# RWKV-7 recurrence of a diffusion step: inverse by doubling on full 128x128 tiles with turns, or on diagonal 64x64 blocks

## The chip, the cores and the metric

The kernel runs on one core of one Trainium2 chip, as one program. The metric is the time of the slowest core on the device, in microseconds; here that is the one core. Everything is fp32, and the program is written engine by engine: each engine has its own list of instructions, and semaphores order them.

## What is computed

One denoising step of a two-layer model on 256 tokens: s=0 is a prompt of 128, s=1 a sample of 128. Layer 0 has an RWKV-7 mixer (8 heads of 64, in both directions z) beside a convolution; layer 1 differential attention; each layer a mixture of experts. The change lies in the RWKV recurrence alone:

```python
def wkv_scan(r, w, k, v, kk, a, s0, reverse):
    def step(s, inp):
        r_t, w_t, k_t, v_t, kk_t, a_t = inp
        sa = jnp.einsum('bhvk,bhk->bhv', s, -kk_t)
        s = (s * w_t[:, :, None, :] + sa[..., None] * (kk_t * a_t)[:, :, None, :]
             + v_t[..., None] * k_t[:, :, None, :])
        return s, jnp.einsum('bhvk,bhk->bhv', s, r_t)
    xs = tuple(jnp.swapaxes(t, 0, 1) for t in (r, w, k, v, kk, a))
    s_fin, y = lax.scan(step, s0, xs, reverse=reverse)
```

The kernel doesn't step through 128 tokens. It forms the 128x128 products of the (decayed) operands of a head, masks them to a strict triangle L, and needs X = (I + L + L^2 + ...) rhs, that is the solution of a triangular system. The outputs are then products with X.

## The kernel before

The stage in question comes after the input projection and before the output projection of layer 0. There are eight units, UNITS = (s, z, q): four heads (i = 0 to 3) of one part s in one direction z. Every unit goes through these parts:

- **gram** (`wkv_gram`, L981, L990): products of the operands OPS, with 64 rows for each head, masked by VectorE into MAT (L2167); L once more the other way round, masked into LX (L2172).
- **rhs** (`wkv_rhs`, L1008, and L1010 for the start state S0 where s=1): the right-hand side, copied by ScalarE (L1661) beside L in LX.
- **levels 0 to 6** (`wkv_level`): LX holds for each head 192 columns, the current power of L (128) and the solution so far (64). Level j multiplies both by the transposed power: the power is squared, and the solution gets its product added. At levels 0 to 4 that is one 128x192 product a head (L1046); VectorE copies the power (L2187) and adds to the solution (L2188), for two heads at a time. Level 5 needs the solution alone (L1053, L2191) and forms one off-diagonal quarter of the next power (L1036, ScalarE L1681); level 6 multiplies that quarter (L1060, L2195).
- **turns 1 to 5** (`wkv_turn`): the transposed power that a level needs is made by four transposes on TensorE (the helper at L855) and two ScalarE copies into LT (the helper at L1525). They wait for the level before, and the level waits for them.
- **known and out** (`wkv_known` L1080, `wkv_start` L1069, `wkv_out` L1094): the outputs, accumulated in banks 6 and 7 of PSUM.

The order is fixed in the list WKV. A unit has ten steps; the next unit starts LAG = 5 steps after it, so in each step an old unit (its steps 5 to 9) and a new one (steps 0 to 4) take turns, by the table ORDER. Between them stands "fill": work of the layers' modulation that needs a weight chunk of 2 MB (`mod` L830, `fold` L843 and L855), and late in the stage pieces of the output projection (L900). All engines go through the same WKV, each doing its own part of a key; VectorE puts one or two taps of the convolution (L2089) behind each entry. TensorE's results go through six banks of PSUM in turn (class Banks): `wait_free` waits until the bank's last content was read, `wait_drained` until a result was copied out.

An fp32 matmul of the program stands in the profile as two MATMUL and two LDWEIGHTS records, a transpose as one of each.

## Time and profile before

| | |
|---|---|
| timed runs | 915.84 us median of 3 (915.27 to 916.16) |
| profiled execution, span from first to last instruction | 912.1 us |
| granted clock, mean over the span | 0.982 |
| TensorE busy (MATMUL records) | 832.8 us, 91% |
| VectorE busy | 508.0 us, 56% |
| ScalarE busy | 177.7 us, 19% |
| recurrence stage, from the first L981 to the last L1094 | 129.8 to 369.3 us |

The profiled execution is known by its span; the timed runs hold a few microseconds more around it. A MATMUL record's duration holds its way through the array, and the next record starts while it is still under way, so busy time is no measure of how much more the engine could do: one has to look at the distance from one start to the next. In a row of the timeline view, "0.97 ... x8" is the time from the first start to the last end of eight records.

### The profile page before, as it was taken

The page shows a single profiled execution, that of the slowest core. Times are in us where ns is not written, and L with a number is a line of the kernel's source. Part 1 is how long each engine was busy: PE and PEld are TensorE (multiplying, and loading weights), DVE is VectorE, ACT ScalarE, POOL GpSimd, SP SyncE. Part 2 cuts the span into 40 slices and gives each one's busy share as a digit, 9 for nine tenths or more (in the row PEclk, how much of TensorE's full clock was granted, in tenths as well). Part 3 has the DMA queues.
Part 4 walks back from the last instruction along what each step waited for, and adds up shares of the span by engine and source line. Part 5 has one row for each costly group of instructions (what it writes and reads, how often), then busy time and mean ns, then how long its engine had stood idle before and what let it go on. Part 6 is the DMA issues. An engine that isn't in the chain of part 4 may idle for free. (4 is left out here: it accounts for less than half of the span.)

```text
span 912.1 us, 14323 instructions
## 1 busy us (share of the span) xinstructions
PE 832.8 (91%) x5238; PEld 506.9 (56%) x5238; DVE 508.0 (56%) x1362; ACT 177.7 (19%) x513; POOL 40.9 (4%) x60
## 2 busy tenths in 40 slices
PE   3999998999999989998989989999879899988985
PEld 0687874767767776565433435444555654433431
DVE  1344588898874586678544336011275776433336
ACT  0125641222121221120100001110562201000000
POOL 1000051000000000000000001000000000000000
PEclk9999999999999999999999999999999999999998
DMA  9951259755454431259999998473200598799993
GB/s 366 408 212 70 93 201 397 281 192 206 167 198 176 186 123 47 70 209 399 390 423 393 374 418 295 156 276 137 93 1 1 224 364 335 299 421 422 389 417 122
DMA packets 29074, 226.91 MB, mean 249 GB/s; under 512 B 4104, under 2 KB 4520, under 8 KB 8032
## 3 DMA queue, kind: packets, MB, share of 16 engines
q1 hardware_dynamic: 25792, 216.68, 59.5%
q0 software_dynamic: 3232, 9.56, 3.3%
q8 instruction: 32, 0.52, 0.2%
q14 instruction: 18, 0.15, 0.0%
HBM read 286.75 MB, written 2.39 MB: 317 GB/s over the span
## 5 line engine op out<-in xcount | busy, mean ns | idle before, releaser
L1234 PE MATMUL ps<-arena 128*32 128x512 f32 x960 | 112.4, 615 | 20.6 <-DMA arena<-in_w_exp 19.2
L1234 PEld LDWEIGHTS ps<-arena 128*32 128x32 f32 x960 | 32.4, 113 | 96.8 <-issue 69.1
L939 PE MATMUL ps<-arena 128*128 128x256 f32 x368 | 81.6, 380 | 1.9 <-ACT arena L1533 1.9
L1525 ACT ACTIVATE arena<-ps 128x256 f32<-128x256 f32 (+1 forms) x106 | 41.7, 435 | 212.8 <-PE ps L855 134.6
L1391 PE MATMUL ps<-arena 128*128 128x512 f32 x192 | 83.0, 592 | 0.1
L939 PEld LDWEIGHTS ps<-arena 128*128 128x128 f32 x368 | 69.0, 189 | 14.5 <-ACT arena L1533 2.1
L855 PE MATMUL ps<-arena 128*128 128x128 f32 x432 | 62.2, 281 | 10.3 <-DVE arena L2688 4.7
L1046 PE MATMUL ps<-arena 128*128 128x192 f32 x320 | 65.3, 351 | 3.8 <-DVE arena L2105 1.6
L1046 PEld LDWEIGHTS ps<-arena 128*128 128x128 f32 x320 | 55.1, 200 | 19.3 <-issue 11.5
L855 PEld LDWEIGHTS ps<-arena 128*128 128x128 f32 x432 | 49.1, 144 | 29.7 <-DVE arena L2188 7.8
L830 PE MATMUL ps<-arena 128*32 128x512 f32 x384 | 51.9, 644 | 14.5 <-DMA arena<-in_cst 13.0
L1245 PEld LDWEIGHTS ps<-arena 128*128 128x128 f32 x480 | 55.0, 191 | 13.5 <-issue 10.4
L2412 DVE TENSOR_SCALAR arena<-arena 128x256 f32<-128x256 f32 x15 | 4.4, 295 | 104.1 <-ACT arena L1735 104.1
L1391 PEld LDWEIGHTS ps<-arena 128*128 128x128 f32 x192 | 36.1, 189 | 45.6 <-issue 45.6
L1245 PE MATMUL ps<-arena 128*128 128x128 f32 x480 | 57.9, 278 | 1.2 <-DVE arena L2389 1.2
L1265 PE MATMUL ps<-arena 128*32 128x512 f32 x480 | 54.6, 595 | 2.3 <-ACT arena L1739 2.3
L2089 DVE SCALAR_TENSOR_TENSOR arena<-arena 128x256 f32<-128x256 f32 x120 | 52.1, 477 | 0.1
L2187 DVE COPY arena<-ps 128x256 f32<-128x256 f32 x80 | 33.6, 420 | 24.5 <-PE ps L1046 24.3
L1273 PE MATMUL ps<-arena 128*128 128x512 f32 x104 | 47.0, 594 | 0.0
L2431 DVE TENSOR_TENSOR arena<-ps,arena 128x512 f32<-128x512 f32 x30 | 20.8, 694 | 36.8 <-PE ps L1265 36.3
L1735 ACT ACTIVATE arena<-ps 128x256 f32<-128x256 f32 x15 | 5.8, 386 | 178.2 <-PE ps L1234 178.2
L1265 PEld LDWEIGHTS ps<-arena 128*32 128x32 f32 x480 | 14.3, 109 | 38.2 <-issue 36.8
(387 smaller groups left out, 1097.5 us busy)
## 6 DMA issues: line engine op xcount, KB each, us to landing
arena<-in_w_exp SPq DMA_DIRECT2D x180, 1024.0 KB
arena<-in_mod_w SPq DMA_DIRECT2D x24, 2048.0 KB, 7.8
arena<-in_od_in_w SPq DMA_DIRECT2D x6, 2048.0 KB, 7.5
arena<-in_ev_in_w SPq DMA_DIRECT2D x5, 2048.0 KB, 28.8
arena<-in_ev_out_w SPq DMA_DIRECT2D x2, 2048.0 KB, 7.5
arena<-gate_rows POOLq DMA_DIRECT2D x8, 512.0 KB, 5.5
arena<-in_od_out_w SPq DMA_DIRECT2D x2, 2048.0 KB, 8.1
arena<-in_ln POOLq DMA_DIRECT2D x2, 1024.0 KB, 6.1
```

The source lines that it names most:

```text
L830: mm = pe.matmul(bank[q:q + 32, :], cond[:, k, :], w[:, k, :], start=(k < 4), stop=(k >= 4), skip_group_check=True)
L855: mm = pe.transpose(bank[:, n * P:(n + 1) * P], t, ident)
L939: mm = pe.matmul(bank[:, n * 256:n * 256 + 256], slot(("evin", i // 4))[:, k, (i % 4) * P:(i % 4 + 1) * P], hT[:, k, :], start=(k == 0), s ...
L1046: mm = pe.matmul(BK.bank(key)[:, (i % 2) * 192:(i % 2) * 192 + 192], lt[i], now[:, i, :], start=True, stop=True)
L1234: mm = pe.matmul(ps[32 * c:32 * c + 32, 6, :], xs[:, k, 32 * c:32 * c + 32], EW[:, c, k * 512:(k + 1) * 512], start=(k == 0), stop=(k == K ...
L1245: mm = pe.matmul(ps[:, 4 + k // 4, (k % 4) * P:(k % 4 + 1) * P], hb[:, s, k * P:(k + 1) * P], sel[:, s, :], start=(s == 0), stop=(s == 1))
L1265: mm = pe.matmul(ps[32 * c:32 * c + 32, 4 + half, :], tH[:, f * P + 32 * c:f * P + 32 * c + 32], w, start=(f == 0), stop=(f == 1), skip_gr ...
L1273: mm = pe.matmul(ps[:, 2 * s + half, :], tG[:, s * P:(s + 1) * P], ysb[s][:, half * 512:(half + 1) * 512], start=False, stop=False, skip_g ...
L1391: mm = pe.matmul(BK.bank(key), hT[:, k, s * T:(s + 1) * T], slot(("odin", c))[:, k, :], start=(k == 0), stop=(k == KT - 1))
L1525: BK.drained_by(A(out, take(key)[:, 0:n], ACT.Copy), key)
L2089: ins = STT(out, src, w, out, ALU.mult, ALU.add)
L2187: own.inc(V.tensor_copy(new[:, pair, 0:P], src[:, :, 0:P]))
```

## The change

The recurrence is done on the two diagonal 64x64 blocks of L instead of the 128x128 tile. `wkv_gram` is split into two entries, g0 and g1, of two heads each. `wkv_blocks` forms both blocks directly and in both orders (the power S_DN and its transpose S_TR), by 64x64 products, masked by one mask tile TRI that VectorE writes ahead of the stage. `wkv_level` squares the powers and the transposed powers as tiles ("D", copied out by ScalarE, `wkv_powers`, one copy for four heads), so there are no turns; the solution ("X", added by VectorE) is a second product. A tile is one head and one half of the rows, and its result stays in the same half: products of the upper half use rows 0 to 63 and columns 0 to 63 of the array, those of the lower half rows 64 to 127 and columns 64 to 127. `halves_of(z)` names the half that comes first in time early, the other late.

In the early half the solution starts from the right-hand side; in the late half it starts from the identity, copied in by ScalarE, so that six levels (0 to 5) end with the block's inverse, transposed. `wkv_late` then forms the late half's right-hand side (known part, S0 part for s=1, and the corner of L times the early solution), ScalarE copies it (U), `wkv_close` multiplies it by the inverse (T), and ScalarE copies the result. The taps behind "fill" are two only in two of five steps. The tables and helpers change with that.

```diff
-    STEPS = ["gram", "rhs"] + list(range(LEVELS)) + ["out"]
+    STEPS = ["g0", "g1", "L", "rhs"] + list(range(LEVELS)) + ["T", "out"]
...
     ORDER = [
-        [("new", "gram"), ("old", ("turn", 3)), "fill", ("old", 3)],
-        ["fill", ("old", ("turn", 4)), ("new", "rhs"), ("old", 4)],
-        [("new", 0), ("old", ("turn", 5)), "fill", ("old", 5)],
-        [("new", ("turn", 1)), "fill", ("new", 1), ("old", 6)],
-        [("new", ("turn", 2)), "fill", ("new", 2), ("old", "out")]]
+        [("new", "g0"), ("old", 3), ("new", "g1"), "fill"],
+        [("old", 4), ("new", "L"), ("new", "rhs"), "fill"],
+        [("old", 5), ("new", 0), "fill"],
+        [("old", 6), ("new", 1), "fill"],
+        [("old", "T"), ("new", 2), "fill", ("old", "out")]]
...
-            WKV.append(("conv", 2 if kind == "fill" else 1))
...
+            WKV.append(("conv", 2 if kind == "fill" and k % LAG in (2, 3) else 1))
...
+    S_TR, S_DN, S_X = slice(0, HD), slice(HD, P), slice(P, P + HD)
+    TRI = sv(25284, P)
...
             for tt in range(2):
...
+                for c in range(2):
+                    for half, rows in ((0, early), (1, late), (0, late), (1, early)):
+                        op = OPS[64 * half:64 * half + 64, z, 2 * q + tt, s]
+                        a, b = (2, 0) if (c == 0) == (rows == early) else (0, 2)
+                        at = tt * P + c * HD
+                        mm = pe.matmul(BK.bank(("L", u, half))[rows, at:at + HD], op[:, a, rows], op[:, b, rows],
+                                       start=True, stop=True)
+                        if tt == 1 and c == 1 and (half, rows) in ((0, late), (1, early)):
+                            mm.then_inc(filled, 1)
...
+                dst = BK.bank(key)[early, (i // 2) * HD:(i // 2 + 1) * HD]
+                mm = pe.matmul(dst, MAT[:, q, i, 2, early], VT[:, s, h * HD:(h + 1) * HD], start=True, stop=(s == 0))
                 if s == 1:
...
+                    mm = pe.matmul(dst, OPS[b:b + 64, z, t, s, 0, early], S0[b:b + 64, z, t, :], start=False, stop=True)
...
-        def wkv_turn(u, j):
-
-            q = UNITS[u][2]
-            for a2 in range(2):
-                BK.wait_drained(pe, ("LX", u, j - 1, a2))
-                transposes(("LT", u, j, a2), [LX[:, q, j % 2, i, 0:P] for i in (2 * a2, 2 * a2 + 1)])
...
         def wkv_level(u, j):
             s, z, q = UNITS[u]
             now = LX[:, q, j % 2]
...
+            tiles = [(i, rows) for i in range(4) for rows in halves_of(z)]
             if j == 0:
                 BK.wait_drained(pe, ("L", u, 1))
+            else:
+                BK.wait_drained(pe, ("D", u, j - 1))
+            if j < LEVELS - 2:
+                key = ("D", u, j)
+                BK.wait_free(pe, key)
+                n = P if j < LEVELS - 3 else HD
+                for i, rows in tiles:
+                    mm = pe.matmul(BK.bank(key)[rows, i * n:i * n + HD], now[rows, i, S_DN], now[rows, i, S_TR],
+                                   start=True, stop=True)
+                if n == P:
+                    for i, rows in tiles:
+                        mm = pe.matmul(BK.bank(key)[rows, i * n + HD:i * n + P], now[rows, i, S_TR], now[rows, i, S_DN],
+                                       start=True, stop=True)
+                mm.then_inc(filled, 1)
+            if j == 0:
                 BK.wait_drained(pe, ("rhs", u, 1))
             else:
...
+                BK.wait_drained(pe, ("X", u, j - 1))
+            key = ("X", u, j)
+            BK.wait_free(pe, key)
+            for i, rows in tiles:
+                mm = pe.matmul(BK.bank(key)[rows, i * HD:(i + 1) * HD], now[rows, i, S_TR], now[rows, i, S_X],
+                               start=True, stop=True)
+            mm.then_inc(filled, 1)
...
+        def wkv_late(u):
+
+            s, z, q = UNITS[u]
             early, late = halves_of(z)
...
+            for half in range(2):
+                BK.wait_free(pe, ("U", u, half))
+            to = lambda i: BK.bank(("U", u, i % 2))[late, (i // 2) * HD:(i // 2 + 1) * HD]
+            for i in range(4):
+                h = 4 * q + i
+                pe.matmul(to(i), MAT[:, q, i, 2, late], VT[:, s, h * HD:(h + 1) * HD], start=(i < 2), stop=False,
+                          skip_group_check=True)
+            if s == 1:
                 for i in range(4):
...
+                    b, t = 64 * (i % 2), 2 * q + i // 2
+                    mm = pe.matmul(to(i), OPS[b:b + 64, z, t, s, 0, late], S0[b:b + 64, z, t, :], start=False, stop=False,
+                                   skip_group_check=True)
+                    if i >= 2:
+                        mm.then_inc(S("y_even"), 1)
+                pe.wait_ge(S("y_even"), 3 * (u - 4) + 2)
+            BK.wait_drained(pe, ("X", u, LEVELS - 2))
+            for i in range(4):
+                mm = pe.matmul(to(i), MAT[early, q, i, 0, late], LX[early, q, 0, i, S_X], start=False, stop=True,
+                               skip_group_check=True)
+                if i >= 2:
                     mm.then_inc(filled, 1)
...
+
+        def wkv_close(u):
+
+            q, late, key = UNITS[u][2], halves_of(UNITS[u][1])[1], ("T", u)
+            BK.wait_free(pe, key)
+            BK.wait_drained(pe, ("U", u, 1))
+            for i in range(4):
+                mm = pe.matmul(BK.bank(key)[late, i * HD:(i + 1) * HD], LX[late, q, 0, i, S_X], LX[late, q, 0, i, S_DN],
+                               start=True, stop=True)
+            mm.then_inc(filled, 1)
...
+            BK.wait_drained(pe, ("T", u))
...
+        def wkv_powers(u, j):
+            key, n = ("D", u, j), P if j < LEVELS - 3 else HD
+            BK.drained_by(A(LX[:, UNITS[u][2], (j + 1) % 2, :, 0:n], quad(take(key)[:, 0:4 * n], n), ACT.Copy), key)
 
         def wkv_rhs(u):
+            s, z, q = UNITS[u]
+            early, late = halves_of(z)
             for half in range(2):
                 key = ("rhs", u, half)
...
+                src = quad(take(key)[early, 0:2 * HD], HD)
+                if half == 0:
+                    eye = ident[late, late].rearrange("p (o n) -> p o n", o=1).broadcast_to([HD, 4, HD])
+                    A(LX[late, q, 0, :, S_X], eye, ACT.Copy)
+                BK.drained_by(A(LX[early, q, 0, half::2, S_X], src, ACT.Copy), key)
+
+        def wkv_late(u):
+            q, late = UNITS[u][2], halves_of(UNITS[u][1])[1]
+            for half in range(2):
+                key = ("U", u, half)
+                BK.drained_by(A(LX[late, q, 0, half::2, S_DN], quad(take(key)[late, 0:2 * HD], HD), ACT.Copy), key)
+
+        def wkv_close(u):
+            q, late, key = UNITS[u][2], halves_of(UNITS[u][1])[1], ("T", u)
+            BK.drained_by(A(LX[late, q, 0, :, S_X], quad(take(key)[late, 0:4 * HD], HD), ACT.Copy), key)
 
...
+            upper, lower = (SU, SL) if at == 0 else (SL, SU)
+            own.inc(V.tensor_copy(TRI[rows, 0:HD], upper[rows, at:at + HD]))
+            own.inc(V.tensor_copy(TRI[rows, HD:P], lower[rows, at:at + HD]))
 
...
         def wkv_level(u, j):
...
+            q, key = UNITS[u][2], ("X", u, j)
             if j == 0:
                 BK.wait_drained(dve, ("rhs", u, 1))
             else:
...
+                BK.wait_drained(dve, ("X", u, j - 1))
+            BK.drained_by(TT(LX[:, q, (j + 1) % 2, :, S_X], take(key)[:, 0:256].rearrange("p (i n) -> p i n", i=4),
+                             LX[:, q, j % 2, :, S_X], ALU.add), key)
```

Where the scheduling table decides, the program's order shows it better. TensorE, the first step of unit 2 (with unit 1 as the old one), before: gram and its L, the turn, a weight chunk, level 3.

```order
L981 MATMUL ps<-arena 128x256 x8
L990 MATMUL ps<-arena 128x128 x4
L855 MATMUL ps<-arena 128x128 x4
L830 MATMUL ps<-arena 32x512 x8
L1046 MATMUL ps<-arena 128x192 x4
```

The same step after the change:

```order
L981 MATMUL ps<-arena 128x256 x4
L1036 MATMUL ps<-arena 64x64 x8
L1040 MATMUL ps<-arena 64x64 x8
L1050 MATMUL ps<-arena 64x64 x8
L981 MATMUL ps<-arena 128x256 x4
L831 MATMUL ps<-arena 32x512 x8
```

Level 3 of the old unit (powers L1036, transposed powers L1040, solution L1050) now stands between the two halves of the gram, and the chunk has moved behind both; the turn is gone and L comes in the next step.

TensorE, fourth and fifth step of unit 2, before: turn 1, level 1, then level 6 and the known part of unit 1, turn 2, a chunk, level 2, the output of unit 1.

```order
L855 MATMUL ps<-arena 128x128 x4
L1046 MATMUL ps<-arena 128x192 x4
L1060 MATMUL ps<-arena 64x64 x4
L1080 MATMUL ps<-arena 128x64 x4
L855 MATMUL ps<-arena 128x128 x4
L830 MATMUL ps<-arena 32x512 x8
L1046 MATMUL ps<-arena 128x192 x4
L1094 MATMUL ps<-arena 128x64 x4
```

And after:

```order
L1063 MATMUL ps<-arena 64x64 x4
L1075 MATMUL ps<-arena 64x64 x4
L1106 MATMUL ps<-arena 128x64 x4
L1036 MATMUL ps<-arena 64x64 x8
L1040 MATMUL ps<-arena 64x64 x8
L1050 MATMUL ps<-arena 64x64 x8
L1086 MATMUL ps<-arena 64x64 x4
L1036 MATMUL ps<-arena 64x64 x8
L1040 MATMUL ps<-arena 64x64 x8
L1050 MATMUL ps<-arena 64x64 x8
L831 MATMUL ps<-arena 32x512 x8
L1120 MATMUL ps<-arena 128x64 x4
```

The closing chain of the old unit, known part of the late half (L1063), corner (L1075), inverse (L1086), output (L1120), has one level of the new unit in each of its two gaps.

VectorE, levels 4 of unit 1 and 0 of unit 2, before:

```order
L2187 COPY arena<-ps 128x2x128
L2188 TENSOR_TENSOR arena<-ps,arena 128x2x64
L2187 COPY arena<-ps 128x2x128
L2188 TENSOR_TENSOR arena<-ps,arena 128x2x64
L2089 SCALAR_TENSOR_TENSOR arena<-arena 128x256
L2187 COPY arena<-ps 128x2x128
L2188 TENSOR_TENSOR arena<-ps,arena 128x2x64
L2187 COPY arena<-ps 128x2x128
L2188 TENSOR_TENSOR arena<-ps,arena 128x2x64
```

And after, levels 4 and 5 of unit 1 and level 0 of unit 2:

```order
L2233 TENSOR_TENSOR arena<-ps,arena 128x4x64
L2138 SCALAR_TENSOR_TENSOR arena<-arena 128x256
L2224 TENSOR_TENSOR arena<-ps,arena 128x2x128 x2
L2138 SCALAR_TENSOR_TENSOR arena<-arena 128x256 x3
L2233 TENSOR_TENSOR arena<-ps,arena 128x4x64
L2138 SCALAR_TENSOR_TENSOR arena<-arena 128x256
L2233 TENSOR_TENSOR arena<-ps,arena 128x4x64
```

A level is one add on VectorE (L2233) instead of two copies and two adds; the masks of the blocks (L2224) have moved here from the gram, among the taps.

## Rows read from the trace of the kernel before

**Rows 1.** The page: the span, and part 1, busy time by engine.

```profile
span 912.1 us, 14323 instructions
PE 832.8 (91%) x5238; PEld 506.9 (56%) x5238; DVE 508.0 (56%) x1362; ACT 177.7 (19%) x513; POOL 40.9 (4%) x60
```

**Rows 2.** Windows: stretch, length, busy by engine (instructions), clock, DMA; units 0, 1.

```profile
core 0: us, PE busy (x) PEld busy (x) DVE busy (x) ACT busy (x) POOL busy (x), PEclk, DMA share, GB/s
129.80:154.00 24.20, 20.62 (x157) 11.76 (x160) 19.72 (x56) 4.92 (x12) 3.19 (x6) 1.00 0.99 379
...
156.80:181.20 24.40, 23.76 (x191) 18.02 (x190) 22.57 (x65) 5.98 (x16) 0.63 (x2) 1.00 0.79 311
```

**Rows 3.** Waits of TensorE, 129.8 to 370 us, first and last of twelve.

```profile
PE ps L855 <- DVE arena L2188: 2.5, 2, 1.9
...
PE ps L1046 <- DVE arena L2167: 0.2, 1, 0.2
```

**Rows 4.** Groups by form, 129.8 to 370 us, TensorE's products: xcount | busy, mean ns.

```profile
L1046 PE MATMUL ps<-arena 128*128 128x192 f32 x320 | 65.3, 351 | 3.8 <-DVE arena L2105 1.6 <-issue 1.3 <-DVE arena L2191 0.3
L830 PE MATMUL ps<-arena 128*32 128x512 f32 x320 | 40.0, 598 | 0.5 <-DVE arena L2167 0.5
L855 PE MATMUL ps<-arena 128*128 128x128 f32 x229 | 34.5, 280 | 4.4 <-DVE arena L2188 2.5 <-DVE arena L2167 1.1
```

**Rows 5.** Groups by form, the same stretch, TensorE's weight loads.

```profile
L1053 PEld LDWEIGHTS ps<-arena 128*128 128x128 f32 x64 | 7.7, 191 | 0.5
...
L990 PEld LDWEIGHTS ps<-arena 64*128 64x128 f32 x64 | 4.9, 187 | 0.3
...
L1060 PEld LDWEIGHTS ps<-arena 64*64 64x64 f32 x64 | 4.3, 134 | 2.5 <-issue 2.5
```

**Rows 6.** Timeline: start, length of burst; one form after another in the array.

```profile
353.83 1.47 PE L1046 MATMUL ps<-arena 128*128 128x192 f32 x8
...
356.85 0.60 PE L855 MATMUL ps<-arena 128*128 128x128 f32 x4
...
253.97 0.97 PEld L1053 LDWEIGHTS ps<-arena 128*128 128x128 f32 x8
...
284.99 0.54 PEld L1060 LDWEIGHTS ps<-arena 64*64 64x64 f32 x8 [0.23 <-issue]
...
322.21 2.00 PE L981 MATMUL ps<-arena 64*128 64x256 f32 x16
```

**Rows 7.** Timeline, s=1: right-hand side, alternating forms.

```profile
244.04 0.43 PE L1010 MATMUL ps<-arena 64*128 64x64 f32 x2
244.40 0.43 PE L1008 MATMUL ps<-arena 128*128 128x64 f32 x2
244.77 0.43 PE L1010 MATMUL ps<-arena 64*128 64x64 f32 x2
```

**Rows 8.** Timeline: bursts on separate tiles of the array.

```profile
653.78 1.01 PEld L1436 LDWEIGHTS ps<-arena 64*128 64x128 f32 x16 [0.17 <-ACT arena L1770]
...
251.50 1.93 PE L830 MATMUL ps<-arena 128*32 128x512 f32 x16
...
162.19 0.88 PEld L1105 LDWEIGHTS ps<-arena 64*128 64x128 f32 x16 [0.23 <-issue]
```

**Rows 9.** Groups by form, 129.8 to 370 us, copies and adds of VectorE and ScalarE.

```profile
L2187 DVE COPY arena<-ps 128x256 f32<-128x256 f32 x80 | 33.6, 420 | 24.5 <-PE ps L1046 24.3
L2188 DVE TENSOR_TENSOR arena<-ps,arena 128x128 f32<-128x128 f32 x80 | 22.5, 281 | 0.0
...
L2191 DVE TENSOR_TENSOR arena<-ps,arena 128x256 f32<-128x256 f32 x8 | 3.4, 425 | 6.7 <-PE ps L1053 6.6
...
L1525 ACT ACTIVATE arena<-ps 128x512 f32<-128x512 f32 x6 | 3.2, 593 | 3.7 <-PE ps L1105 3.7
```

**Rows 10.** Windows and timeline around one stretch at half the clock.

```profile
244.00:247.40 3.40, 3.40 (x20) 2.89 (x20) 1.39 (x4) 1.22 (x4) 0.78 (x2) 1.00 0.75 316
247.40:250.80 3.40, 3.40 (x13) 3.40 (x12) 2.55 (x9) 0.00 (x0) 0.00 (x0) 0.50 0.02 5
...
246.58 4.55 PE L1046 MATMUL ps<-arena 128*128 128x192 f32 x16
```

## What the change does to the time: a prediction

> **What bounds the kernel now.** I read the page first: TensorE is busy 91% of the span [rows 1], but its records are pipelined, so that share says little. The change touches one stage, the RWKV recurrence: eight units of four heads, from the first gram product at 129.8 us to the last output product at 369. Next I read the windows by unit: in the second unit's stretch of 24.4 us TensorE shows 23.8 us and VectorE 22.6 us [rows 2], so VectorE follows closely there. The list of TensorE's waits decides between them: in 240 us its twelve rows add up to 11.5 us [rows 3], nine of them (8.6 us) at levels and turns. None of the twelve names a DMA, though in the first unit the transfers fill the queue (0.99, in the second 0.79 [rows 2]). So TensorE's own work sets the stage's time, and what the stage loses the kernel loses: the projection and norms behind it need its last product.
>
> What counts is therefore the interval between records, not a record's own duration. An fp32 product is two records, a transpose one. The groups by form give the counts [rows 4, 5]; the timeline gives the intervals: (length of a burst minus the last record's own time) / (records minus one) [rows 6]:
> - 128x192 level products: (1.47 - 0.35)/7 = 0.160 us a record; transposes: (0.60 - 0.28)/3 = 0.107.
> - 128x128 weights with 64 moving columns (L1053): (0.97 - 0.19)/7 = 0.111. 64x64 weights with 64 columns (L1060): (0.54 - 0.13)/7 = 0.058. The load of the weights sets both; half the weight columns, half the interval.
>
> **What goes.** 320 level records x 0.160 = 51.2; 160 of the transposes on L855 (four a level, five levels, eight units; the others stay) x 0.107 = 17.1; L1036 and L1060, 128 x 0.058 = 7.4; L1053, 64 x 0.111 = 7.1; L990, 32 pairs x 0.118 (below) = 3.8; the right-hand side, 32 x 0.111 = 3.6 in the four units of s=0, and in those of s=1 32 alternations of L1008 and L1010, which take 0.365 each because the array changes its form at each [rows 7], 11.6. Sum 101.8 us.
>
> **What comes.** A unit's levels now are 240 records of 64x64 weights with 64 columns: levels 0 to 3 have 48 (powers, transposed powers, solution), level 4 has 32, level 5 has 16. The masked blocks are 32 more (they use all four quarters of the array; four at once would save another 3.8 us, which I don't count). These 272 x 8 = 2176 records alternate between the upper-left and lower-right quarter of the array. Does such a pair run together? No record of before has that form; the bounds are 0.029 a record (pair = one record of 0.058) and 0.058 (one after the other). Two rows show separate tiles running side by side: the scores (L1436) put two heads on the two row halves, and 16 loads of 128 columns take 1.01 us, (1.01 - 0.19)/7 = 0.118 a pair, 6% over one alone [rows 5, 6, 8]; and L830 has 16 records of 0.6 us in 1.93 us, four column tiles at a time [rows 4, 8]. A diagonal pair differs in both. I take 0.030: 65.3 us.
> The rest runs alone at 0.058: right-hand side of the early half, 32 x 0.058 = 1.9 for s=0; for s=1 the 32 alternations stay, with half the weights, between 0.26 and 0.365, I take 0.31, 9.9; the late half's known part 64 x 0.058 = 3.7; its S0 part for s=1, 4 x (8 x 0.058 + 0.35 until the engine has seen its own products finish) = 3.3 (0.35 is about one alternation); the corner product and the inverse's product, 3.7 each. Sum 91.5 us, so **-10.3**.
>
> **Changes of form.** Each costs about 0.365 - 2 x 0.111 = 0.14 us [rows 6, 7]. I counted them in the program's order: 17 a unit instead of 16 (the split gram and the late half add what the turns and level 5 drop), two more for s=1: 16 x 0.14 = **+2.3**.
>
> **Waits.** Before, a level goes round twice: turn, two ScalarE copies, level, then two VectorE copies of 0.420 and two adds of 0.281. Now a level waits for one ScalarE copy of 128x512 (0.593) and one VectorE add of 128x256 (0.425) [rows 9], and these run side by side. The shortest cover is between levels 3 and 4: the solution's 16 records (0.5) and half a gram (half of 2.0 less its end, 0.8 [rows 6]), 1.3 us, against 0.6 for the copy and 0.3 for a record's own time. The closing chain (corner, copy, inverse product, copy, output) is spread over steps 3 and 4 with a level of the next unit in each gap; in the last unit that cover is gone and it pays two waits of some 0.7 us (a ScalarE copy and a record's own time), but it drops three of the turns' waits. VectorE loses 7.8 us a unit and gets 6 x 0.425: 22.6 - 5.3 = 17.3 of at least 22. ScalarE, busy 6.0 of 24.4 us [rows 2], has room for its longer copies. So most of the 8.6 us goes; I keep 2.2: **-6.4**. In the first two of five steps, where all gram masks and both block masks stand, VectorE may still come late by tenths: up to 4 us in the range.
> The convolution taps (20 a unit now, 25 before) end about six units in; their reader comes after that, so nothing. The four mask copies onto TRI lie on VectorE ahead of the first projections, after what TensorE waits for: nothing. In the first unit, where DMA is at 0.99, a gain beyond the two us of this sum would meet transfers that are late.
>
> **Sum.** -10.3 + 2.3 - 6.4 = -14.4 us. Against the profiled span: 912.1 - 14.4 = 897.7; the three timed runs (median 915.8) lie 3.7 above the span, which gives **901.4 us**. With all small bounds one way (0.029, alternation 0.26, no cost for forms, all waits gone, four block tiles at once) it is 889; with 0.033 (+6.5) and half the waits' term (+3.2) it is 911.
>
> **Rivals.**
> *A: the pairs don't run together, and it is slower.* Both tiles of a pair write the same bank of PSUM, in separate partitions. In the trace, the row halves that overlap (L990, L1436) write two banks, and the column tiles that share a bank (L830) use all 128 rows; no row shows two row tiles in one bank. If the bank keeps them apart, the interval is 0.058: 2176 x 0.028 = +61 us, 962 us. It decides from 14.4/2176 = 0.0066 over my value, so from 0.037 us a record. The Trainium skill, "TensorEngine Tiling (Array Packing)", section "Restrictions and Gotchas", says that different row tiles cannot access the same PSUM bank simultaneously; taken as it stands that is this rival, and no run here shows it yet. For the pairs speaks that L830's four tiles share a bank as long as partitions differ. Chance 0.12.
> *B: they overlap, but the engine cannot start records so fast.* The shortest interval that holds over 16 records is (0.88 - 0.13)/15 = 0.050 (the weight loads of L1105 [rows 8]); nothing in the trace asks for less. Between 0.037 and 0.050, say 0.044: +30, 932 us. Against it: in L830's burst four records are started in each round, and none is held up. Chance 0.13.
> *C: the clock.* Three short stretches of the stage ran at a granted 0.50, the lower of the two levels. Ahead of one the engine did the alternation of L1008 and L1010, and then 16 level records took 4.55 us [rows 10] where 16 x 0.160 is 2.6: a stretch costs some 2 us, and seven more would undo the gain. The alternations stay, so I expect the same three; if the short records bring ten more, it is 921 us. Chance 0.08.
> That VectorE becomes the bound I leave inside the forecast: 17.3 us a unit is too far under TensorE's 22 to 23.
>
> **How the numbers follow.** Forecast 0.67, its own range 889 to 911; A 0.12, B 0.13, C 0.08. The range 887 to 932 takes in the forecast, C and the half of B, 0.80; the other half of B and A stay out. About 0.2% (1.8 us) is what a measurement of this kernel tells from no change. Faster: the forecast but for its edge, and part of C, 0.66; within 0.2%: 0.07; slower: A, most of B, part of C, 0.27.
>
> **What would show it.** Right: the level's 64x64 records in pairs a few ns apart, 16 of them in about 0.5 us plus their own time; a unit's stretch 1.5 to 2.5 us shorter; VectorE at 75% instead of 92% in the second unit; TensorE's waits in the stage under 5 us. Wrong: 16 records in 0.9 us (A) or 0.7 us (B); more stretches at 0.50 (C); waits of TensorE for ScalarE's 128x512 copy or VectorE's add, which would take the waits' term away; more than 0.2 us at each change of form.

## The result: twice the forecast gain, and the profile after

| | before | after |
|---|---|---|
| timed runs, median | 916.0 us (915.27 to 920.79, four) | 887.76 us (885.31 to 891.02, four) |
| profiled span | 912.1 | 883.5 |
| recurrence stage, first gram to last output product | 129.8 to 369.3 = 239.5 | 129.8 to 340.2 = 210.4 |

The ratio is 0.9683, 95% interval 0.9639 to 0.9727: 28 us less, where -14.4 was forecast. The time lies on the predicted side and just inside the predicted range (887 to 932), but below the forecast's own range (889 to 911); the gain is twice as large. The stage is 29.1 us shorter and the rest 0.5 us longer, so all of it came from where the change was made.

The windows of the first two units (stretch, length, busy time by engine, clock, DMA share), as in [rows 2]:

```profile
129.80:156.40 26.60, 25.05 (x311) 13.84 (x310) 18.47 (x53) 5.64 (x12) 3.20 (x6) 0.87 0.92 349
156.40:177.50 21.10, 21.10 (x398) 15.95 (x394) 16.66 (x42) 6.04 (x14) 1.00 (x2) 1.00 0.89 355
```

The second unit takes 21.1 us instead of 24.4, and TensorE is never idle in it; VectorE is at 16.66 of 21.10, 79% (92% before). In the first, part of the stretch runs at half the clock (mean 0.87); it takes 26.6 us, against 27.0 before (129.8 to 156.8, of which [rows 2] show the part to 154.0).

The timeline of the third unit (start, length of a burst), rows of form 64x64:

```profile
178.59 0.68 PE L1036 MATMUL ps<-arena 64*64 64x64 f32 x16
179.10 0.63 PE L1040 MATMUL ps<-arena 64*64 64x64 f32 x16
179.57 0.63 PE L1050 MATMUL ps<-arena 64*64 64x64 f32 x16
180.13 1.13 PE L981 MATMUL ps<-arena 64*128 64x256 f32 x8
...
184.64 0.46 PE L1050 MATMUL ps<-arena 64*64 64x64 f32 x10
184.89 0.28 PE L998 MATMUL ps<-arena 64*64 64x64 f32 x2
184.93 0.28 PE L1050 MATMUL ps<-arena 64*64 64x64 f32 x3
184.99 0.22 PE L998 MATMUL ps<-arena 64*64 64x64 f32 x1
...
185.06 0.68 PE L998 MATMUL ps<-arena 64*64 64x64 f32 x27
```

L1036, L1040 and L1050 are the power, the transposed power and the solution of a level. From 179.10 to 179.57, 16 records: 0.029 each, the pair as fast as one record alone [rows 6]. Both tiles of a pair write one bank, and their records start 6 ns apart. L998 are the blocks on all four quarters, and they begin before the L1050 ahead of them in the program have all started.

TensorE's waits in the stage (line, what it waits for: us in total, times, longest), all of them:

```profile
PE ps L1075 <- DVE arena L2233: 1.9, 1, 1.9
PE ps L981 <- DVE arena L2019: 1.5, 1, 1.5
```

3.4 us, where [rows 3] begin a list of 11.5. To see the whole loss, I took the distance from each record's start to the next one's in the stage, and what of it is over the least distance that the two forms (the rows and columns of the array that a product takes up) have in the trace (0.160 behind 192 moving columns, 0.107 ahead of 128 weight columns, 0.053 for 64 by 64), where it is over by more than 0.02 us. This excess is sorted by where it lies: in a stretch at half the clock; behind a gap in which TensorE had nothing under way (standstill); at a change of the array's form; else.

| us in the stage (places) | before | after | difference | forecast |
|---|---|---|---|---|
| records at their pace | 194.6 | 174.7 | -19.9 | -10.3, with 1.4 of waiting for S0 |
| standstill | 17.1 (30) | 4.5 (5) | -12.6 | -6.4 |
| changes of form | 12.1 (135) | 15.2 (169) | +3.1 | +2.3 |
| half the clock | 6.2 | 7.3 | +1.1 | 0 |
| other | 9.4 | 8.7 | -0.7 | 0 |

The standstill of before is more than the list of waits, since a gap is counted from the last record's end. A record that nothing follows goes on for its way through the array: at each stop 0.165 us (0.162 to 0.168) are lost besides the gap, 5 us at thirty stops.

### The profile page after: what moved, and what is told of

Its sections match the earlier page's. It is cut to its first block and busy times, and to the rows that moved or that the text cites. A ratio compares the mean times of both kernels' runs of the same rounds, so it can differ in the third digit from the quotient of the medians.

```text
span 883.5 us, 17443 instructions
## 1 busy us (share of the span) xinstructions
PE 813.9 (92%) x6902; PEld 489.8 (55%) x6902; DVE 475.9 (54%) x1238; ACT 179.0 (20%) x497; POOL 40.7 (5%) x60
## 5 line engine op out<-in xcount | busy, mean ns | idle before, releaser
L940 PEld LDWEIGHTS ps<-arena 128*128 128x128 f32 x368 | 69.0, 189 | 14.5 <-ACT arena L1562 2.1
L1274 PEld LDWEIGHTS ps<-arena 128*128 128x128 f32 x480 | 55.0, 191 | 13.6 <-issue 10.5
L1420 PEld LDWEIGHTS ps<-arena 128*128 128x128 f32 x192 | 36.1, 189 | 45.6 <-issue 45.6
L1274 PE MATMUL ps<-arena 128*128 128x128 f32 x480 | 57.9, 278 | 1.2 <-DVE arena L2429 1.2
L856 PE MATMUL ps<-arena 128*128 128x128 f32 x272 | 37.7, 282 | 6.3 <-DVE arena L2728 4.5
L856 PEld LDWEIGHTS ps<-arena 128*128 128x128 f32 x272 | 31.0, 144 | 18.7 <-DVE arena L2728 6.3
L2471 DVE TENSOR_TENSOR arena<-ps,arena 128x512 f32<-128x512 f32 x30 | 20.8, 694 | 36.0 <-PE ps L1294 35.5
L1686 ACT ACTIVATE arena<-ps 128x512 f32<-128x512 f32 (+1 forms) x40 | 22.4, 559 | 74.5 <-PE ps L1040 67.7
L1896 DVE TENSOR_TENSOR arena<-ps,arena 128x512 f32<-128x512 f32 x24 | 16.5, 692 | 36.7 <-PE ps L831 36.6
L2233 DVE TENSOR_TENSOR arena<-ps,arena 128x256 f32<-128x256 f32 x48 | 20.2, 423 | 25.0 <-PE ps L1050 24.6
L1554 ACT ACTIVATE arena<-ps 128x512 f32<-128x512 f32 x26 | 14.7, 594 | 90.7 <-PE ps L1420 74.2
```

The costliest lines, as they stand in the source:

```text
L856: mm = pe.transpose(bank[:, n * P:(n + 1) * P], t, ident)
L940: mm = pe.matmul(bank[:, n * 256:n * 256 + 256], slot(("evin", i // 4))[:, k, (i % 4) * P:(i % 4 + 1) * P], hT[:, k, :], start=(k == 0), s ...
L1274: mm = pe.matmul(ps[:, 4 + k // 4, (k % 4) * P:(k % 4 + 1) * P], hb[:, s, k * P:(k + 1) * P], sel[:, s, :], start=(s == 0), stop=(s == 1))
L1420: mm = pe.matmul(BK.bank(key), hT[:, k, s * T:(s + 1) * T], slot(("odin", c))[:, k, :], start=(k == 0), stop=(k == KT - 1))
L1686: BK.drained_by(A(LX[:, UNITS[u][2], (j + 1) % 2, :, 0:n], quad(take(key)[:, 0:4 * n], n), ACT.Copy), key)
L2233: BK.drained_by(TT(LX[:, q, (j + 1) % 2, :, S_X], take(key)[:, 0:256].rearrange("p (i n) -> p i n", i=4), LX[:, q, j % 2, :, S_X], ALU.add ...
```

## Experiments

Lengths are those of the stage in the profile unless said otherwise; before 239.5, after 210.4. Two profiles of the changed kernel differ by 5.0 us in span, by 0.5 in the stage and by 0.8 in standstill (4.5 and 5.3). x5, x6, x9, x10, x13 and x14 were executed once each. The stages also differ in how much of them ran at half the clock, and it is said where that matters.

### x1: one half at a time (do pairs make the pace?)

```diff
-            tiles = [(i, rows) for i in range(4) for rows in halves_of(z)]
+            tiles = [(i, rows) for rows in halves_of(z) for i in range(4)]
```

> The changed kernel, with the products of a level issued as four early heads and then four late heads, where the changed kernel alternates early and late. Theory P: the two diagonal blocks run side by side because neighbours in the order lie on different quarters of the array; 16 records that follow each other on one quarter take 0.058 us each, so the 1920 level records cost 1920 x (0.058 - 0.0295) = 55 us more, 883.5 + 55 = 938 us of span. Theory Q: the engine looks past the records that wait for their quarter and starts those of the other; then eight records of each half still run beside each other and the span stays within 5 us of 883.5.

Span 899.0, stage 225.9: 15.5 more, and neither theory; 6.8 us of it ran at half the clock, against 13.7 in the changed kernel, so the order costs some 4 us more than that. Ratio to before 0.9898 (0.9862 to 0.9935), so most of the gain is gone. The timeline shows why it is not 55:

```profile
181.10 0.79 PE L1036 MATMUL ps<-arena 64*64 64x64 f32 x13
181.67 0.27 PE L1040 MATMUL ps<-arena 64*64 64x64 f32 x1
181.73 0.22 PE L1036 MATMUL ps<-arena 64*64 64x64 f32 x1
181.78 0.22 PE L1040 MATMUL ps<-arena 64*64 64x64 f32 x1
181.78 0.22 PE L1036 MATMUL ps<-arena 64*64 64x64 f32 x1
```

L1040 starts while three of L1036's sixteen records haven't, and so it is at each change of half: of eight records of a half, five run alone and three beside the next half. In these rows sixteen records take 0.58 us instead of 0.47; the last eight of a level have no next half beside them, and over all levels the pace goes from 0.0295 to 0.040 a record. So the side-by-side running of quarters is what the change lives on, and the engine looks past waiting records, but here by three only.

### x2: blocks by pairs (do four run at once?)

```diff
-            for tt in range(2):
-                for c in range(2):
-                    for half, rows in ((0, early), (1, late), (0, late), (1, early)):
...
+            for pairs in (((0, early), (1, late)), ((0, late), (1, early))):
+                for tt in range(2):
+                    for c in range(2):
+                        for half, rows in pairs:
```

> The changed kernel, with the block products ordered so that eight pairs on two quarters come first and eight pairs on the other two behind them, where the changed kernel goes round all four quarters. Theory P: four run at once now, 0.018 us a record; by pairs it is 0.029, so 256 x 0.0115 = 3 to 4 us more (span 886.5 to 887.5). Theory Q: the starts of records limit them and the quarters do not matter, or the engine looks past a busy quarter: less than 1 us.

L998's pace goes from 0.018 to 0.024 a record, 1.6 us, between the two theories, and one stop of 1.2 us comes at a solution (213.1 in all). By time x2 and the changed kernel can't be told apart (0.9716, 0.9672 to 0.9761). The four quarters do run at once; by pairs half of that stays, in keeping with x1.

### x3, x5, x6, x14: what made TensorE stand still before

These runs take the kernel before and let every level and turn read the level-0 power, solution and transposed power, so the recurrence's result is not computed. In x3 TensorE's waits for the level before fall away; x5 keeps them and shortens VectorE's copies; x6 does both; x14 is x6 with the fill at the end of each step.

```diff
-            now = LX[:, q, j % 2]
+            now = LX[:, q, 0]
...
-                BK.wait_drained(pe, ("LX", u, j - 1, 1) if j <= LEVELS - 2 else ("X", u, j - 1))
...
-                    own.inc(V.tensor_copy(new[:, pair, 0:P], src[:, :, 0:P]))
+                    own.inc(V.tensor_copy(new[:, pair, 0:8], src[:, :, 0:8]))
...
-        [("new", "gram"), ("old", ("turn", 3)), "fill", ("old", 3)],
-        ["fill", ("old", ("turn", 4)), ("new", "rhs"), ("old", 4)],
+        [("new", "gram"), ("old", ("turn", 3)), ("old", 3), "fill"],
+        [("old", ("turn", 4)), ("new", "rhs"), ("old", 4), "fill"],
```

> The kernel before, with its levels and turns reading the level-0 power, solution and transposed power in every level, so that TensorE waits for no copy or addition of the level before; every instruction of every engine stays, the recurrence's result is not computed. It measures what the waits at levels and turns cost. Theory W: the list of waits counts only the time after the last record's end, and a stop also costs that record's way through the array; by the distances from start to start the stops at levels and turns cost about 14 us, so 912 - 14 = 898 us of span, as far as VectorE keeps up. Theory V: the list's 8.6 us is all there is, 903.5. Theory D: VectorE, 92% busy in the second unit, takes over as the bound and TensorE waits for free banks instead: above 906.

> The kernel before, with VectorE's copies of the power cut from 256 to 8 columns for each pair of heads (80 copies of 0.42 us become short ones) and every wait left where it was; the levels read the level-0 power and transposed power, and the recurrence's result is not computed. Of the 17.1 us that TensorE stood still in the stage (start to start, beyond the next record's own pace), 11.9 stayed when the levels waited for nothing. Theory D: most of the rest was VectorE coming late to free banks and to mask, and its load is the cause; with the load gone and the waits kept, 7 us or less stay. Theory L: the chain of copy, turn and level itself is too long; then 13 us or more stay.

> The kernel before, with the same short copies and, in addition, no wait of levels and turns for the level before (the recurrence's result is not computed). Theory D: 5 us of standstill stay, hardly less than with the waits kept. Theory L: 5 us stay here too, but 8 us less than with the waits kept.

> The kernel before with short copies and no waits of levels and turns for the level before (the recurrence's result is not computed), and with the fill at the end of each step, as in the changed kernel. 11.2 us of standstill stayed with the fill at its old places. Theory O: 6 us or less. Theory B: 9 us or more.

| | list of waits | standstill (stops) |
|---|---|---|
| before | 11.5 | 17.1 (30) |
| x3, no waits of level for level | 8.3 | 11.9 (19) |
| x5, short copies | 10.2 | 14.1 (23) |
| x6, both | 8.4 | 11.2 (15) |
| x14, both, fill last | 5.4 | 8.1 (13) |

The rest of the kernel gets other values (it is 7.6 us shorter in x3), so the span says little here. In x3 the list falls by 3.2 and the standstill by 5.2, eleven stops fewer: theory W was right that a stop costs more than its gap, but 14 us were not to be had so, and theory V's sum is wrong too. Taken off the stage alone, W asks for 225.5, V for 230.9 and D (VectorE takes over) for 233.4 or more; it is 236.7, with some 3 us of that from a longer time at half the clock (17.1 us against 10.2). D is nearest: all that stays in the list but 0.4 us names VectorE. VectorE's copies (x5) are worth 3.0 us, which is theory L there (13 or more stay), and in x6 with its 11.2 both theories, 5 us, are wrong: the two together explain 5.9 of 17.1. These rows of x6's waits of TensorE show what stays: a bank that VectorE has not read yet (L2098, the gate's), and an addition behind the convolution's reciprocal (L2181).

```profile
PE ps L1040 <- DVE arena L2098: 2.6, 2, 1.6
PE ps L855 <- DVE arena L2181: 1.9, 1, 1.9
PE ps L981 <- DVE arena L1963: 1.6, 1, 1.6
PE ps L843 <- DVE arena L1844: 0.9, 1, 0.9
PE ps L830 <- DVE arena L2160: 0.6, 3, 0.3
```

With the fill last (x14) the waits of L843 and L830 are gone, and there are 3.1 us less in all: between what either theory asked. Its list:

```profile
PE ps L855 <- DVE arena L2181: 1.9, 1, 1.9
PE ps L981 <- DVE arena L1963: 1.6, 1, 1.6
PE ps L855 <- DVE arena L2098: 1.1, 1, 1.1
PE ps L855 <- DVE arena L2160: 0.5, 3, 0.2
PE ps L1040 <- DVE arena L2160: 0.3, 2, 0.2
```

### x4, x9, x10, x13: what ended the standstill in the changed kernel

x4 loads VectorE again; x9 puts the gram's halves together; x10 gives the taps their old number; x13 puts fill, gram and taps back in their old places.

```diff
 (x4)
+            for k in range(2):
+                own.inc(V.tensor_copy(SPARE[:, 4 * q + 2 * (j % 2) + k, :], take(key)[:, 0:256]))
 (x9)
-        [("new", "g0"), ("old", 3), ("new", "g1"), "fill"],
+        [("new", "g0"), ("new", "g1"), ("old", 3), "fill"],
 (x10)
-            WKV.append(("conv", 2 if kind == "fill" and k % LAG in (2, 3) else 1))
+            WKV.append(("conv", 2 if kind == "fill" else 1))
 (x13, with x10's line)
-        [("new", "g0"), ("old", 3), ("new", "g1"), "fill"],
-        [("old", 4), ("new", "L"), ("new", "rhs"), "fill"],
-        [("old", 5), ("new", 0), "fill"],
+        [("new", "g0"), ("new", "g1"), "fill", ("old", 3)],
+        ["fill", ("old", 4), ("new", "L"), ("new", "rhs")],
+        [("new", 0), "fill", ("old", 5)],
```

> The changed kernel, with two further copies of 128x256 on VectorE (0.42 us each) into unused memory ahead of each addition of a level, so that VectorE's work of a unit is back at the 22 us of the kernel before and the solution's way through VectorE takes 1.27 us instead of 0.43. Theory S: the stops went because turns are gone and a level waits for two engines side by side, with cover to spare; the stage loses less than 2 us. Theory R: they went because VectorE has room now; then some 8 to 12 us of the stage come back, span 892 to 896.

> The changed kernel, with the two halves of a unit's gram next to each other, so that VectorE gets the four masks of 0.8 us in one row and TensorE has no half gram left between level 3 and what follows. Half of the standstill that the change took away stayed when the kernel before was rid of its waits and of VectorE's copies; it lay at transposes and products that wait for a bank that the masks of a whole gram free. Theory G: the split is what ended it: 2 to 4 us of standstill come back, stage 212.5 to 214.5. Theory H: the shorter masks and additions ended it: less than 1 us.

> The changed kernel, with 25 convolution taps a unit on VectorE as in the kernel before, where the changed kernel has 20. Theory S: VectorE has room and the order of the taps changes nothing, stage within 1 us of 210.4. Theory R: the looser row of taps is part of what ended the standstill: 2 us or more come back.

> The changed kernel, with the modulation and the pieces (fill) and the taps at their places in the order of the kernel before, and the gram in one: the order that belongs to the change is taken back as far as its parts allow. Theory O (order): the places of the fill ended standstill, and 3 us or more come back over the 3.3 to 4.5 of the changed kernel. Theory B (fewer and shorter turns in PSUM: no turns' banks, one bank for a power of four heads): the order is not what counts, 4 to 6 us in all.

- x4: 214.6, the list of waits 7.2 instead of 3.4. VectorE's room is worth some 4 us, more than theory S allows and half of what R asks; the time is 0.9758 (0.9717 to 0.9799).
- x9: standstill 5.0, list 3.1; the split is not what ended it (theory H). The stage is 205.7 because only 3.4 us of it ran at half the clock, against 13.7; a single profile, and the other order of the gram may not be the reason.
- x10: 211.0, standstill 5.1, list 3.4 as in the changed kernel: nothing, as theory S and the prediction said.
- x13: 220.8, of which 20.5 us ran at half the clock, and 13.0 us of standstill: theory O. The places of the gram and of the taps by themselves (x9, x10) left it at 5.0 and 5.1, so the fill's place is what is left, though it was not put back alone. The two waits of TensorE that lead its list:

```profile
PE ps L1075 <- DVE arena L2233: 5.0, 5, 2.1
PE ps L1036 <- DVE arena L2224: 3.3, 3, 1.5
```

With the fill ahead of the blocks, level 0 (L1036) comes right behind the right-hand side and stands until VectorE has masked the blocks (L2224); with it ahead of level 5, the corner product (L1075) stands until the early solution is added (L2233). In the change's order the fill lies in both gaps. The change's new steps thus live on its order: with the old one the standstill would have fallen by 4.1 us only.

### x7, x8, x12, and x11: a faster version

x7 issues the right-hand side of s=1 by kind, x8 in addition the start-state products of the late half ahead of its known part, and x12 also cuts a reciprocal of VectorE in two. x11 is the changed kernel unaltered, run beside x12.

```diff
 (x7, x8, x12)
-            for i in range(4):
+            for part in range(s + 1):
+                for i in range(4):
...
+                    if part == 0:
+                        mm = pe.matmul(dst, MAT[:, q, i, 2, early], ..., start=(i < 2 or s == 0), ...)
+                    else:
+                        mm = pe.matmul(dst, OPS[b:b + 64, z, t, s, 0, early], ..., start=False, ...)
 (x12)
-            own.link(V.reciprocal(sigb[s], sigb[s]))
+            own.link(V.reciprocal(sigb[s][:, at:at + 256], sigb[s][:, at:at + 256]))
```

> The changed kernel, with the right-hand side of the s=1 units as four 128-row products and then four 64-row products, where the changed kernel alternates. Theory F: each change of the array's form costs about 0.1 us, and the first record of a new form comes 0.05 late; 24 changes go, and the 64-row products run in pairs: 2.1 us a unit become 0.9, 4 to 5 us less in the stage (210.5 to 206). Theory N: what follows the right-hand side waits for VectorE or ScalarE anyway: less than 1.5 us.

> The changed kernel, with the right-hand side by kind and, in the late half, the start-state products ahead of the known part, so that TensorE has 16 records to do before it must have seen their end. Theory F: 4 to 5 us for the right-hand side and 4 x 0.26 = 1 us for the wait that is covered now; stage 205, span 878. Theory N: less than 2 us together.

> The changed kernel once more, unaltered, beside the next one: span 883 to 886, as in its first profile.

> The changed kernel, with both orders of the runs before (right-hand side by kind, start-state products first) and, on VectorE, the reciprocal of 128x512 in the convolution's branch (3.35 us in one row) cut into two halves that lie a step apart. Theory F: 3 us of form changes go, and TensorE's longest wait left, 1.9 to 2.5 us for an addition behind that reciprocal, goes too: stage 205, about 5 us less time than the unaltered kernel beside it. Theory N: the wait turns up at another addition, and less than 2 us are gained.

The timeline of the s=1 right-hand side, in the changed kernel:

```profile
254.22 0.33 PE L1017 MATMUL ps<-arena 128*64 128x64 f32 x2
254.48 0.33 PE L1019 MATMUL ps<-arena 64*64 64x64 f32 x2
254.73 0.33 PE L1017 MATMUL ps<-arena 128*64 128x64 f32 x2
```

and in x7, where L1018 are the 128-row products and L1021 the 64-row ones:

```profile
256.49 0.68 PE L1018 MATMUL ps<-arena 128*64 128x64 f32 x8
257.10 0.45 PE L1021 MATMUL ps<-arena 64*64 64x64 f32 x8
257.48 1.50 PE L831 MATMUL ps<-arena 128*32 128x512 f32 x12
```

An alternation takes 0.26, eight of them 2.06 us; by kind the same records take 0.99: about 4 us in four units, as theory F has it for these records. The stage gains 3.0 (207.4), between the two theories: 2.0 us of new standstill at other places take part of it back, and 10.2 us of it ran at half the clock against 13.7, which by the sorting above is 1.8 of the 3.0. The time doesn't differ from the changed kernel's (0.9666, 0.9623 to 0.9709). x8 gives 206.9 (time 0.9642, 0.9603 to 0.9680): the start-state order would be worth half a microsecond, against the 1 expected, and that is no more than two profiles of one kernel differ by. The longest wait left in both is that of the corner product (L1075; L1078 and L1079 in these kernels), and VectorE's timeline in the changed kernel shows what it waits behind:

```profile
306.89 3.35 DVE L2206 RECIPROCAL arena<-arena 128x512 f32<-128x512 f32 x1
310.28 0.69 DVE L2207 TENSOR_TENSOR arena<-arena 128x512 f32<-128x512 f32 x1
311.00 0.76 DVE L2233 TENSOR_TENSOR arena<-ps,arena 128x256 f32<-128x256 f32 x2
```

In x12 the reciprocal lies in two rows of 1.75 us, and that wait (here L1082) is down to 0.2:

```profile
PE ps L1056 <- DVE arena L2246: 1.1, 1, 1.1
PE ps L1056 <- issue: 1.1, 2, 0.9
PE ps L834 <- issue: 1.0, 1, 1.0
PE ps L1082 <- DVE arena L2246: 0.2, 1, 0.2
```

but 3.2 us turn up at a solution (L1056) and at the modulation (L834): theory N on the wait, theory F on the time. x12 has a median of 881.75 us (879.77 to 882.86; ratio 0.9601, 0.9571 to 0.9632) beside x11's 887.82 (881.72 to 891.12; 0.9662, 0.9624 to 0.9701): 6 us less by the medians, in the stage 205.8 against 210.9. The two intervals overlap at their edges.

The 5.1 us of the stage are for the most part clock: 6.8 us of x12's stage ran at half the clock and 13.7 of x11's, which by the sorting above is 3.7 us. The stretch that is gone is the one behind L1075's stop. In the changed kernel that stop ends at 311.58, and the windows behind it are:

```profile
311.60:312.00 0.40, 0.40 (x7) 0.40 (x8) 0.40 (x2) 0.00 (x0) 0.00 (x0) 1.00 0.00 0
312.10:318.80 6.70, 6.70 (x64) 5.84 (x62) 4.47 (x3) 1.04 (x3) 0.00 (x0) 0.50 0.01 2
```

The same stop lasts 1.8 to 3.1 us in eight profiles of the changed kernel and its variants, and in each a stretch at half the clock begins about at its end or up to 2.2 us behind it. Shorter ones go either way: 0.9 us in x1 has one 3.0 us behind it, 1.1 us in x9 and 0.2 us in x12 have none. So a stop can cost more than its gap and its tail. Over the six runs each, the mean granted clock is 0.9775 (x12) and 0.9763 (x11); an estimate from that difference over the span is 1 us, so the clock is the lesser part of the 6 us of time.

## Where the prediction held and where it failed

Two terms of the sum were too small: the waits, -6.4 forecast and -12.6 measured, where the round of a level, the mechanism named, is less than half of it; and the records, -10.3 forecast and -19.9 measured, where the mechanism held and sizes were off. By the prediction's own steps:

- **What bounds the stage**: right. TensorE's work does, and what the stage lost the kernel lost.
- **Pairs, 0.030 a record**: right, 0.0295. Rival A (0.058, the bank keeps the tiles apart) is out. The rule from the Trainium skill, "TensorEngine Tiling (Array Packing)", section "Restrictions and Gotchas", that different row tiles can't access one bank at the same time, does not show as time here: the two tiles write separate partitions of one bank and run side by side. Rival B (starts limited to 0.044) is out too: L998's records start at 0.018.
- **Blocks as pairs, 7.7 us**: too dear. They run on four quarters, 4.6 at their pace; the prediction had seen the 3.8 that this may save and not counted it. x2 shows that this side-by-side running is real.
- **Right-hand side 11.8, late half 7.0 (1.4 of it waiting for S0), corner and inverse 7.4**: an alternation took 0.26 instead of 0.31, the right-hand side 10.7; the late half 4.6 at its pace; corner and inverse 7.4.
- **What goes, 101.8**: by the same sums the removed parts held 1.8 us more at their pace (levels 52.1 for 51.2, L1036 and L1060 8.2 for 7.4). These small terms and the blocks all err to one side and make 8 to 9 of the 14 us that were missing, more than the waits do.
- **Changes of form, +2.3**: near by luck. It was 16 more places at 0.14 by the sum; it is 34 more at 0.09 to 0.10, +3.1, so two misses offset each other.
- **Waits, -6.4: the step whose mechanism failed.** It was -12.6, half of it unseen for two reasons. First, the sum took the list of waits as the loss, and a stop costs 0.165 us more than its gap; 25 stops fewer are 4.1 us of tails, and x3 shows the same (list -3.2, standstill -5.2 at eleven stops). Second, it put the gain down to the shorter round of a level, at levels and turns alone. Of the 8.6 us that the list has there, only 3.2 go when no level waits for the one before (x3); 2.9 of them are waits for the gate (L2105) and the gram's masks (L2167, 1.3 with the last of [rows 3]), whose banks VectorE reads late, and the fill's own waits (L843, L830) stand in the same list:

```profile
PE ps L1046 <- DVE arena L2105: 1.6, 2, 1.1
PE ps L855 <- DVE arena L2167: 1.1, 5, 0.3
PE ps L843 <- DVE arena L1851: 0.9, 1, 0.9
PE ps L830 <- DVE arena L2167: 0.5, 3, 0.2
```

  From 17.1 us, that round and VectorE's copies take 5.9 (x6), the fill at the end of a step 3.1 more (x14), and the rest of the change 3.6 down to 4.5. The prediction counted the fill's new places for nothing, and the new steps need them: x13 gives back 8.5.
- **Taps, nothing**: right (x10). **The first unit**: its waits at L843, L855 and L1046 went as well (0.9, 0.6 and 0.4), the first by the fill's place (x14), and none of TensorE's waits there names a transfer.
- **Clock (C)**: the stage ran 13.7 us at half the clock against 10.2, 1.1 us more by the table. The same three were expected because the alternations stay; they stayed, but the changed kernel's two stretches lie elsewhere, 2.1 us behind the stop at L981 and 0.5 us behind the one at L1075. Between runs it varies by more (3.4 in x9 to 20.5 in x13). Behind a long stop at L1075 there is one each time (x12); before, the first unit had the same stop of 1.5 us at L981 and no stretch behind it, so what sets the others stays open.
- **What would show it**: 16 records in 0.47 us plus their own time, waits of 3.4 us: as said. The second unit became 3.3 us shorter, outside the 1.5 to 2.5 forecast, and that was the sign that the sum was short.

What the last 3.6 us are is not settled: the smaller need of PSUM banks (none for turns, one for a power of four heads) was not tried alone.

## What to carry to other kernels

Price a stop of TensorE from start to start: the gap in the list plus the last record's way through the array, and count stops, not only microseconds. When a change also rewrites the order, ask for each piece of independent work which wait it now stands in, and price that as a part of its own; taken back, it cost 8.5 us of standstill here. Small products on separate quarters of the array pay off if neighbours in the program lie on different quarters; products of one form should stand together (sixteen records in 0.99 us instead of 2.06), though in x7 alone that did not show in the time.

## What was not expected of the hardware

- Records of one program order overtake each other: a product on a free quarter starts while earlier ones on a busy quarter wait, past three waiting records in x1 and past six, three on each of two quarters, where L998 starts at 184.89. The Trainium skill, "TensorE: Matmul & The Clock Gate", section "Architectural detail: the array is 16× 32×32, not 1× 128×128", says that the engine's queue is a partial reorder window which pulls weight loads ahead of matmuls in flight; in this trace matmuls overtake as well.
- Four 64x64 records of fp32 start in 0.058 us, the time of one alone, and the first of a new form comes mostly 0.09 to 0.10 us late, whatever the forms are.
